# Rotary score products on 64 array rows instead of zero-padded keys on 128

## The diff under test

`krT` holds the rotary key once per token, on both halves of the partitions, without zeros. The second matmul of each score takes only the 64 rows that belong to its head, rows 0 to 63 for even heads and 64 to 127 for odd ones. The memset of the zeros and its semaphore are gone, and one copy of 128 partitions stands in place of two of 64.

```diff
--- before.py
+++ after.py
@@ -1365,7 +1365,7 @@
         qT = place("qT", [P, HEADS, SEQ], offset=o); o += 16384
         vv = place("vv", [P, 2, HEADS * VD], offset=o); o += 16384
         qrT = place("qrT", [P, 8, SEQ], offset=o); o += 8192
-        krT = place("krT", [P, 2, SEQ], offset=o); o += 2048
+        krT = place("krT", [P, SEQ], offset=o); o += 1024
         pr = place("pr", [P, 2, 3 * P], offset=o); o += 3072
         pT = place("pT", [P, 2, 3 * P], offset=o); o += 3072
         msm = place("msm", [P, 256], offset=o); o += 1024
@@ -1385,7 +1385,7 @@
         NMX, SUM = msm[:, 8:72], msm[:, 72:136]
         MAXS = msm[:, 136:200]
 
-        for name in ("ml_in", "ml_half", "ml_kz", "ml_cg", "ml_sq", "ml_rs", "ml_cn", "ml_tr", "ml_chi", "ml_clo", "ml_krT", "ml_pa",
+        for name in ("ml_in", "ml_half", "ml_cg", "ml_sq", "ml_rs", "ml_cn", "ml_tr", "ml_chi", "ml_clo", "ml_krT", "ml_pa",
                      "ml_pv", "ml_S", "ml_mx", "ml_nm", "ml_exp", "ml_P", "ml_PT", "ml_PTe", "ml_O", "ml_Ohi", "ml_Olo",
                      "ml_qr", "ml_qrt", "rope_pos", "rope_arg", "rope_sin", "rope_done", "ml_X", "ml_XA", "ml_XD"):
             sem(name)
@@ -1517,11 +1517,12 @@
             def scores(hd):
                 if hd >= 2:
                     pe.wait_ge(sem("ml_mx"), hd - 1)
+                lo = (hd % 2) * 64
                 for t in range(2):
                     n = (t + 1) * P
                     dst = PS[:, hd % 2, t * P:t * P + n]
                     pe.matmul(dst, qT[:, hd, tok(t)], kT[:, hd, 0:n], start=True, stop=False)
-                    ins = pe.matmul(dst, qrT[:, hd // 2, tok(t)], krT[:, hd % 2, 0:n], start=False, stop=True)
+                    ins = pe.matmul(dst, qrT[lo:lo + 64, hd // 2, tok(t)], krT[lo:lo + 64, 0:n], start=False, stop=True)
                 ins.then_inc(sem("ml_S"), 1)
 
             def transpose_probabilities(hd):
@@ -1714,10 +1715,7 @@
                 dve.wait_ge(sem("ml_chi"), t + 1)
                 dve.tensor_tensor(cTL[:, :, tok(t)], PS[:, 2 * t + 1, 0:384].rearrange("p (k n) -> p k n", n=P),
                                   cTH[:, :, tok(t)], ALU.subtract)
-                if t == 0:
-                    dve.wait_ge(sem("ml_kz"), 1)
-                dve.tensor_copy(krT[0:ROPE, 0, tok(t)], PS[0:ROPE, 2 * t + 1, 384:512])
-                dve.tensor_copy(krT[ROPE:P, 1, tok(t)], PS[ROPE:P, 2 * t + 1, 384:512]).then_inc(sem("ml_krT"), 1)
+                dve.tensor_copy(krT[:, tok(t)], PS[:, 2 * t + 1, 384:512]).then_inc(sem("ml_krT"), 1)
 
             def turn(t):
 
@@ -1797,7 +1795,6 @@
 
         def mla_early(pool):
 
-            pool.memset(krT[:, :, :], 0.0).then_inc(sem("ml_kz"), 1)
             pool.dma_start(cg[:, 0:Q_LORA], a["q_g"].partition_broadcast(P)).then_inc(sem("ml_cg"), 16)
             pool.dma_start(cg[:, Q_LORA:Q_LORA + KV_LORA], a["kv_g"].partition_broadcast(P)).then_inc(sem("ml_cg"), 16)
```

## The computation

```python
MLA_HEADS = 16
MLA_NOPE = 128
MLA_ROPE = 64
ATTN_BLOCK = 128
...
    q = jnp.concatenate([q_nope, apply_rope(q_rope, cos, sin)], axis=-1)
    kv = (rmsnorm(c_kv, kv_norm_g) @ w_ukv).reshape(bsz, seq, MLA_HEADS, MLA_NOPE + MLA_V)
    k_nope, v = jnp.split(kv, [MLA_NOPE], axis=-1)
    k_rope = apply_rope(k_rope, cos, sin)
    k = jnp.concatenate(
        [k_nope, jnp.broadcast_to(k_rope[:, :, None, :], (bsz, seq, MLA_HEADS, MLA_ROPE))], axis=-1)
    o = causal_attention_blocked(q, k, v)
    return o.reshape(bsz, seq, MLA_HEADS * MLA_V) @ w_out
...
        s = jnp.einsum('bthd,bshd->bhts', qi, k).astype(jnp.float32) * scale
```

## The kernel as it stood

| what | value |
|---|---|
| median of 3 runs | 1204.39 us (1204.19 to 1208.22) |
| profiled execution, its own time | 1204.39 us |
| its span in the profile | 1202.6 us |
| TensorE matmul busy | 1142.2 us (95%) |
| TensorE weight load busy | 947.9 us (79%) |
| VectorE busy | 700.5 us (58%) |
| ScalarE busy | 553.8 us (46%) |
| chain that ended last, share of TensorE | 85% |
| granted TensorE clock, mean | 0.985 |

### One profiled run, no edit

One profiled execution on the slowest core, in us unless ns is written; L12 is line 12 of the kernel. 1 busy time (PEld: TensorE's weight loads), 2 busy tenths in 40 slices (PEclk: granted clock), 3 DMA queues, 4 the chain that ended last, 5 costly groups with the idle time before them and its releaser, 6 DMA issues.

```text
span 1202.6 us, 14494 instructions
## 1 busy us (share of the span) xinstructions
PE 1142.2 (95%) x5536; PEld 947.9 (79%) x5540; DVE 700.5 (58%) x734; ACT 553.8 (46%) x583; POOL 141.3 (12%) x145
## 2 busy tenths in 40 slices
PE   7999998999899899999889999997989989999987
PEld 4888887888788688888777888886878768888865
DVE  5554545577886645445676444457855565445465
ACT  5434433567434543443455343435554544443344
POOL 3000002201601300000242000004100130000022
PEclk9999999999999899999999999999999989999999
DMA  7755553744343455455346554552522355555531
GB/s 271 245 188 183 189 186 113 273 172 143 117 150 138 173 208 187 175 202 181 118 169 217 205 199 181 182 192 84 208 105 70 105 184 210 176 187 195 177 137 53
DMA packets 30537, 205.92 MB, mean 171 GB/s; under 512 B 3504, under 2 KB 3536, under 8 KB 7072
## 3 DMA queue, kind: packets, MB, share of 16 engines
q1 hardware_dynamic: 27216, 194.00, 44.8%
q0 software_dynamic: 3280, 11.35, 2.9%
HBM read 204.29 MB, written 1.05 MB: 171 GB/s over the span
## 4 chain that ended last, share of the span: by engine, by line
PE 85%; DVE 8%; POOL 2%; ACT 2%; issue 1%; DMA 1%; DVEq 0%; POOLq 0%; ACTq 0%
PE PS L197 26%; PE PS L199 26%; PE PS L198 26%; DVE h L313 3%; PE PS L512 2%; DVE WL L173 1%; PE PS L354 1%; DVE hn L341 1%; DMA QG<-pre_g 1%; DVE XL L381 1%; PE PS L1523 1%; PE PS L1524 1%; ACT WH L167 0%; POOL hn L1345 0%; ACT junk L272 0%
## 5 line engine op out<-in xcount | busy, mean ns | idle before, releaser
L173 DVE TENSOR_TENSOR WL<-raw,WH 128x2048 fp32r<-128x2048 f32 x168 | 385.3, 2295 | 305.0 <-ACT WH L167 304.9
L167 ACT ACTIVATE WH<-raw 128x2048 fp32r<-128x2048 f32 x183 | 349.8, 1912 | 289.7 <-PE PS L199 284.3
L197 PE MATMUL PS<-WH,XH 128*128 128x512 f32 (+2 forms) x992 | 378.8, 382 | 6.3 <-DVE XL L381 4.9
L199 PE MATMUL PS<-WL,XH 128*128 128x512 f32 (+2 forms) x992 | 373.9, 377 | 0.0
L198 PE MATMUL PS<-WH,XL 128*128 128x512 f32 (+2 forms) x992 | 373.9, 377 | 0.0
L197 PEld LDWEIGHTS PS<-WH,XH 128*128 128x128 f32 x992 | 188.3, 190 | 43.4 <-DVE WL L173 4.8
L199 PEld LDWEIGHTS PS<-WL,XH 128*128 128x128 f32 x992 | 187.7, 189 | 34.2
L198 PEld LDWEIGHTS PS<-WH,XL 128*128 128x128 f32 x992 | 188.3, 190 | 32.5
L197 PE MATMUL PS<-WH,HH 128*128 128x512 f32 x320 | 124.9, 390 | 0.0
L199 PE MATMUL PS<-WL,HH 128*128 128x512 f32 x320 | 124.6, 389 | 0.0
L198 PE MATMUL PS<-WH,HL 128*128 128x512 f32 x320 | 124.6, 389 | 0.0
(11 more groups left out here) (255 smaller groups left out, 1102.5 us busy)
## 6 DMA issues: line engine op xcount, KB each, us to landing
raw<-stream SPq DMA_DIRECT2D x183, 1024.0 KB, 4.8
QG<-pre_g POOLq DMA_DIRECT2D x8, 512.0 KB, 7.6
PG<-post_g POOLq DMA_DIRECT2D x8, 512.0 KB, 6.7
h<-x SPq DMA_DIRECT2D x2, 512.0 KB, 7.3
out<-h SPq DMA_DIRECT2D x4, 256.0 KB, 2.0
wsT<-gm_w POOLq DMA_DIRECT2D x1, 512.0 KB, 9.8
gm_g<-gm_g POOLq DMA_DIRECT2D x1, 512.0 KB, 9.1
gm_b<-gm_b POOLq DMA_DIRECT2D x1, 512.0 KB, 12.3
```

Source lines behind the costliest of these rows:

```text
L167: act.activation(WH[:, n % RING, :], raw[:, n % RING, :], ACT.Copy).then_inc(sem("w_hi"), 1)
L173: dve.tensor_tensor(WL[:, n % RING, :], raw[:, n % RING, :], WH[:, n % RING, :], ALU.subtract).then_inc(sem("w_lo"), 1)
L197: pe.matmul(out_ap, xh, wh, start=start, stop=False)
L199: return pe.matmul(out_ap, xh, wl, start=False, stop=stop)
```

## A guess before measuring

The prediction took TensorE to bound the attention heads and summed 1204.4 us + 8.4 for 28 round trips at 0.30 - 0.5 for the copies = 1212.3 us, range 1203.5 to 1221.

## On the chip

Change in run time: +0.61%.

The changed kernel took 1215.75 us (median of 9 runs, 1211.39 to 1217.59) against 1208.22 us of the kernel before in the same series (1204.19 to 1210.29): a ratio of 1.0061, 95% interval 1.0044 to 1.0079. It is slower by about 7.4 us.

What follows compares the result with a forecast made beforehand.

Steps and rivals of the forecast that it cites:

- What bounds the heads: Attention heads: TensorE, busy 54.61 of 55 us, sets the time; a delay there is paid in full, except in the first heads.
- A narrow product is no shorter: Rotary score products on 64 rows instead of 128: the columns stay the same, so no shorter matmul was expected.
- The price of a round trip: Scores, judged from the two dtT transposes: weight load not hidden on entry or return, 0.30 us lost per round trip.
- How many trips are paid: Scores: 32 round trips (16 heads, two query blocks), about 28 in the full stretch, 28 x 0.30 = 8.4 us.
- What the copies give back: Before each block's rotary queries: two 0.29 us copies gone, one of two waits in slack, 0.3 to 0.6 us saved.
- the slack that the forecast allowed for one of them: TensorE's two waits for the key copy: one was taken to lie in slack, so removing its copy would save nothing.
- The starting value: Whole kernel: the sum started from 1204.4 us, then 8.4 added for round trips and 0.5 taken off for copies.
- the half per cent from which the forecast called it slower: Whole kernel: chances given as faster 0.03, within half a per cent 0.37, slower 0.60.
- The other side: Scores: half the array loads weights as smoothly, 0.30 us belongs to the transposes; 1203.9 us, no change; no separate chance given.

## Afterwards

### Why the prediction was right

The main cause of the measured outcome: TensorE pays about 0.18 us on average (0.2 in a head without waits) each time the row count of its products changes between 128 and 64, and the change puts four such passages into each head, 64 in all, into a stretch that TensorE bounds. The loss in the heads was 9.1 us (86.2 to 95.3 us), measured alike in the changed kernel and with the narrow product alone (95.3 us, whole kernel 0.70% slower). With the two products of the second query block swapped, so that each head has two passages and the same four products, the heads took 90.1 us and the kernel was 0.16% slower. With every score product on 64 rows, which leaves out half of the plain product and again has two passages per head, they took 89.6 us and the kernel was 0.22% slower. The swapped order on full rows cost nothing (86.2 us).

Point by point:

- **What bounds the heads.** The forecast took TensorE as the bound, busy 54.61 of 55 us. Right: the added time of TensorE passed into the length of the stretch except for what its own waits took up. Those waits shrank from 5.4 to 2.8 us, so 9.1 + 2.6 = 11.7 us of TensorE time became 9.1 us of delay.
- **A narrow product is no shorter.** Right. On 64 rows a 128-column and a 256-column product take 0.23 and 0.43 us from start to start when the rows stay the same, as on 128 rows; the weight load takes 184 to 188 ns against 190. The Trainium skill, page "TensorE: Matmul & The Clock Gate", section "Step-by-step: what each phase is for", says of the weight load that its time scales with the columns and that the count of rows doesn't matter. The durations of the loads in this trace agree.
- **The price of a round trip.** The forecast read 0.30 us from the only earlier place of the kind, two 16-row transposes in a full stream. The mechanism was right, the term a little too small: 11.7 us over 32 round trips (from 128 rows to 64 and back) are 0.37 us. In that reading 0.42 us were lost in all, of which 0.12 were put down to the transposes' own work by an estimate; at the price measured here only about 0.05 would be left for them. The runs show four parts of about 0.1 us: on each passage the next weight load begins only when the matmul ahead is nearly through (0.08 us before its record ends), and then nothing hides it. The Trainium skill, on the same page and in the same section, says that a load is pulled ahead of matmuls in flight where the row groups don't conflict or where it goes to the background buffer. In this case the trace shows that between products of equal rows (the load begins 0.11 to 0.22 us ahead of its matmul) and not where the row count changes (both begin together).
- **How many trips are paid.** The forecast took 28 of 32, leaving out the first heads. By the measured price it was 9.1 / 0.37, about 25. Too small a price and too large a count nearly cancel, and that they do is luck: 8.4 us were forecast for the heads and 9.1 measured.
- **What the copies give back.** Forecast 0.3 to 0.6 us from one copy less per token block. From the end of the stage before to the first score the changed kernel took 43.0 us where the kernel before took 43.6; three kernels with one copy took 42.8 to 43.2 and three with two copies 43.6 to 43.8. TensorE's two waits for the key fell from 1.07 and 1.12 us to 0.78 and 0.81. Right, at the upper end: both waits fell, so the slack that the forecast allowed for one of them did not show. In the whole kernel's time this is too small to see: 1215.75 us with one copy, 1215.97 with two and the narrow product alone. That the memset on GpSimd was off the path fits this; no run took it away by itself.
- **The starting value.** The forecast added its 7.9 us to 1204.4 us, the median of three executions, and came to 1212.3. The kernel before had a median of 1208.2 us over nine executions, and the changed kernel 1215.75. The difference was forecast as 7.9 us and measured as about 7.4 (5.3 to 9.5 by its interval); the base was 3.8 us low. The measured 0.61% lies only a little above the half per cent from which the forecast called it slower, and its interval reaches below. That the profiled execution after stood 11.4 us above the one before is in part the clock: 3.5 us of it lay ahead of the attention stage, where TensorE was granted a clock of 0.98 instead of 0.99 for the same matmuls. At that point the kernel with the narrow product alone was no later than the kernel before (815.8 against 816.1 us), and a kernel with full rows, memset and two copies came at 818.6.
- **The other side.** The case in which half the array takes its weights as smoothly as the whole would have given no change. It is out: each full-row product next to a narrow one lost as much as the narrow one.

Not shown: what the hardware does in the 0.1 us before the load. The profile shows it as issue time, with nothing waited for.

### What to carry to other kernels

Between products on 128 rows, taking a zero-padded operand down to the rows that it needs saved no TensorE time here, and cost about 0.18 us at each passage between row counts. Where narrow products must be used, group them: the same four products cost 0.78 us per head more with four passages and 0.39 with two (heads with odd number). Zero padding to the full array was the cheaper form in this stream, at the price of one small copy per token block. The one way in which narrow products gained time was side by side: two heads in direct succession on opposite halves of the array took 2.06 us in place of 2.44. That was seen once, in the kernel that leaves out half of the plain product; whether the rotary products of two heads, put next to each other, would repay their passages is not shown.

### What the runs showed of the hardware

- A passage between 128 and 64 rows costs the same in both directions (0.1 us before the load, 0.1 us for the unhidden load), and the same for rows 0 to 63 and 64 to 127: heads on either half took 1.99 us.
- The price does not shrink with the length of the product: the 128-column and the 256-column products lose alike, 0.09 to 0.11 us each at a passage out and the same again at one in.
- From rows 0 to 63 directly to rows 64 to 127 there was no such loss: products of two heads took turns, their 256-column passes starting 0.10 to 0.12 us apart in place of 0.22.
- The granted clock was 1.00 through the heads in every kernel, with and without narrow products. Over the whole kernel it differed between executions of the same program (0.978 to 0.986 in 26 of the kernel before, which took 1210.1 to 1204.2 us), so that single executions are compared best at the same clock.
